# An RWKV-7 / short-convolution step: key mixture from ScalarE's scaled shifted rows, x and first weights in halves, receptance and gate on 322 columns, no products with the zero state

## The chip, the core and the metric

The kernel runs on one NeuronCore of a Trainium2 chip. TensorE (PE) multiplies; VectorE (DVE), ScalarE (ACT) and GpSimd (POOL) work on tiles in on-chip memory; SyncE (SP) issues the DMAs. Each engine works through its own queue in order, and the queues meet at semaphores. The metric is the device time of one execution in microseconds (us).

## What is computed

One step of a two-layer decoder. Layer 0 mixes tokens with RWKV-7, layer 1 with a short gated convolution; each mixer stands between two half-weighted SwiGLU blocks. Tokens: 16 meta tokens, a prompt of 256, and 8 running sequences of 8 new tokens: T = 16 + 256 + 64 = 336 columns. The width is 1024. Cut to what matters:

```python
x = x + 0.5 * swiglu(rmsnorm(x, ffn_norm[0, 0]), w_gu[0, 0], w_down[0, 0])   # first block
h = rmsnorm(x, mix_norm[0])
prev = concat([shift0, h[:-1]])        # the token before; zero for the prompt, a state for each sequence
xr, xw, xk, xv, xa, xg = [h + (prev - h) * mu[c] for c in range(6)]
r, k, v = xr @ Wr, xk @ Wk, xv @ Wv                     # receptance, key, value
decay = exp(-exp(-softplus(-(w0 + tanh(xw @ w1) @ w2)) - 0.5))
a = sigmoid(a0 + (xa @ a1) @ a2);  g = sigmoid(xg @ g1) @ g2        # rate, gate
for t:  S = S * decay + (S @ -kk_t) b_t' + v_t k_t';  y_t = S @ r_t   # S is 0 at the prompt's start
o = (groupnorm(y) + bonus(r, k, v)) * g;  x = x + o @ Wo
# second block, then layer 1 (short convolution) with its two blocks, final rmsnorm
```

Layer 1 reads only the last two meta tokens, so from o on 322 columns (T - 14) are used, and still fewer in the last block. All tokens are needed for the state, hence 336 columns up to there.

## The kernel before

Activations lie with the width on partitions: a row tile is 128 channels by 336 tokens, and 8 of them (k or m = 0 to 7) make up x. Every fp32 product is made of three passes: a number is split into a rounded high half (ScalarE writes `whi`, `xhi`) and the rest (VectorE writes `wlo`, `xlo`), and PE adds w_hi x_hi, w_hi x_lo and w_lo x_hi. All weights come as a stream of slots of 1 MB (2048 columns), alternating between two raw buffers. For each slot SP loads `raw[par]` (L271 to L279), ScalarE makes the high half (`split_act`, L252), VectorE the low half (`split_dve`, L257), and PE multiplies by it (`pe_pair`, L339, in the blocks; `project`, L818, in the mixer). The raw buffer is loaded again when the low half is done; the high half is overwritten when PE has used the slot. A slot is 2 output tiles x 8 row tiles x 3 passes = 48 matmuls.

**Start** (L1825 to L1880). SP issues x whole, the vectors `vec` (norm scales, mu and so on), the first two slots, the constants. ScalarE and VectorE go through the 8 row tiles in turn with `res_act` (L310) and `res_dve`, `res_dve_after` (L282, L295): VectorE scales the tile, ScalarE squares it and rounds it to `xhi`, VectorE adds the square to `acc` and makes `xlo`. After three tiles the first slot is split. In block 0 PE runs the first slot, then the sum of squares over partitions (`norm_pe`, L321), then the second slot. `norm_act` (L327) makes the inverse root with Ln and Exp, each of which has its own table to load; VectorE multiplies each slot's gate and up parts by it, and PE's third slot waits for that (`scaled`, L357).

**Mixer.** `mix_pe` (L798), `mix_act` (L1203), `mix_pool` (L1459) and `mix_dve` (L1514) hold the order of each engine, written out by hand. VectorE makes the normalised rows `hc` (`normed`, L1543). GpSimd makes xx = prev - h tile by tile: the subtraction (L1464), the first column (L1465), the 8 columns that open a sequence (L1467). VectorE makes each mixture from xx and hc (`mixed`, L1526), ScalarE its high half (`x_hi_tile`, L1218), VectorE its low half (`low`, L1538). Slots 0 to 3 are the key (mixture XK), slot 4 the inner decay product with its outer weights, slot 5 the same for the rate, slots 6 to 9 the receptance (XR), slot 10 the inner gate product (XG), 11 to 14 the value (XV), slot 15 the gate's outer product. PE's groups of two PSUM banks are taken out by ScalarE (`evac`, L1231), and `open_group` waits for that. `t_lo` (`lora_low`, L1547) is the low half of the inner decay result, which PE needs for `out_w` (L858).

**Chunks** (`chain_pe`, L1032). The recurrence runs in chunks of 32 tokens, in the order 9, 10 (the sequences), then 0 to 8 (the prompt). For each chunk PE adds the state's part (`step_x`, L1066, 16 products), ScalarE copies the result to `xs`, PE solves (`step_u`, L1082), makes the state's new part (`step_s`) and the outputs (`read_out`, L1133: for a prompt chunk 16 products with the state and 16 with the solved rows). Chunk 0, third in order, starts from a state of zeros.

## Time and profile before

| | us |
|---|---|
| median of 3 runs (lowest, highest) | 1416.7 (1416.14, 1418.6) |
| the profiled execution | 1416.59 |
| its span in the trace | 1414.8 |

| engine | busy, us | share of the span |
|---|---|---|
| PE, matmuls | 1357.9 | 96% |
| VectorE | 856.3 | 61% |
| ScalarE | 588.1 | 42% |
| GpSimd | 23.6 | 2% |

Where the time lies in the span: block 0 from 14.9 to 261.6, the mixer to 579.9, then the second block, the short convolution's layer with its two blocks, and the end at 1414.8. A busy matmul overlaps the one before it, so a busy PE is not PE at its peak; the distance from one matmul's start to the next tells its pace. The granted clock (PEclk) is a share of 2.4 GHz. The bracket at the end of a timeline's row is the engine's idle time just before that instruction and what ended it; a line number is a line of the kernel, and several instructions in a row of a group are merged (x8).

### The profile page before, as it was taken

What the parts mean: (1) busy time and instruction counts of PE and PEld (TensorE: products, weight loads), DVE (VectorE), ACT (ScalarE), POOL (GpSimd) and SP (SyncE); (2) the same over time, 40 slices, a digit from 0 to 9 for tenths busy, and PEclk for the clock granted to TensorE, in tenths of its full rate; (3) what the DMA queues carried; (4) which work ended last, traced back from release to release, by engine and by line L of the source; (5) the groups of instructions that cost most, each with busy time, mean ns of one, the idle gap of its engine ahead of it and who ended that gap; (6) DMA issues with size and microseconds to landing.
All of it is one profiled execution on the core that took longest, in us unless ns stands there. A gap on an engine that the chain in (4) does not pass through costs nothing.

```text
span 1414.8 us, 28208 instructions
## 1 busy us (share of the span) xinstructions
PE 1357.9 (96%) x11574; PEld 1326.4 (94%) x11574; DVE 856.3 (61%) x1312; ACT 588.1 (42%) x776; POOL 23.6 (2%) x38
## 2 busy tenths in 40 slices
PE   5999999698999998999999999999999999999997
PEld 5999999687899886999999999999999999999996
DVE  5555544677996577755554455555547766555543
ACT  6333333376553434533333353333333345333332
POOL 0000000302000000000000000000000000000000
PEclk9999999899999999999999999999999999999999
DMA  6433344332342113344334444443444444444342
GB/s 232 145 129 141 130 143 140 123 121 71 93 149 85 38 47 114 136 148 146 146 126 153 164 152 148 148 148 122 144 166 137 147 147 149 148 148 148 123 146 97
DMA packets 44219, 188.96 MB, mean 134 GB/s; under 512 B 15888, under 2 KB 17296, under 8 KB 28016
## 3 DMA queue, kind: packets, MB, share of 16 engines
q1 hardware_dynamic: 44144, 187.89, 38.3%
q8 instruction: 56, 0.92, 0.3%
q14 instruction: 19, 0.16, 0.0%
HBM read 182.65 MB, written 5.22 MB: 133 GB/s over the span
## 4 chain that ended last, share of the span: by engine, by line
PE 92%; DVE 3%; ACT 2%; issue 1%; POOL 1%; DMA 0%; ACTq 0%; DVEq 0%; SPq 0%
PE psum L346 50%; PE psum L378 22%; PE psum L828 4%; PE psum L518 4%; PE psum L873 2%; PE psum L854 1%; DVE w_lo L260 1%; PE psum L963 1%; PE psum L947 1%; PE psum L1079 1%; PE psum L1112 1%; PE psum L1148 1%; ACT w_hi L255 1%; PE psum L1097 1%; PE psum L1161 1%
## 5 line engine op out<-in xcount | busy, mean ns | idle before, releaser
L260 DVE TENSOR_TENSOR w_lo<-w_raw,w_hi 128x2048 fp32r<-128x2048 f32 (+1 forms) x186 | 384.4, 2067 | 221.0 <-ACT w_hi L255 220.7
L346 PE MATMUL psum<-x_hi,w_hi 128*128 128x322 f32 (+2 forms) x1600 | 499.7, 312 | 16.5 <-DVE w_lo L260 16.5
L255 ACT ACTIVATE w_hi<-w_raw 128x2048 fp32r<-128x2048 f32 (+1 forms) x186 | 322.2, 1732 | 443.8 <-PE psum L346 226.9
L346 PE MATMUL psum<-x_hi,w_lo 128*128 128x322 f32 (+2 forms) x1600 | 500.5, 313 | 0.0
L346 PE MATMUL psum<-x_lo,w_hi 128*128 128x322 f32 (+2 forms) x1600 | 500.1, 313 | 0.0
L346 PEld LDWEIGHTS psum<-x_hi,w_hi 128*128 128x128 f32 x1600 | 303.9, 190 | 18.1 <-DVE w_lo L260 17.9
L346 PEld LDWEIGHTS psum<-x_hi,w_lo 128*128 128x128 f32 x1600 | 302.6, 189 | 0.0
L346 PEld LDWEIGHTS psum<-x_lo,w_hi 128*128 128x128 f32 x1600 | 301.7, 189 | 0.2
L378 PE MATMUL psum<-h_hi,w_lo 128*128 128x322 f32 (+2 forms) x704 | 219.9, 312 | 0.0
L378 PE MATMUL psum<-h_lo,w_hi 128*128 128x322 f32 (+2 forms) x704 | 219.3, 311 | 0.0
L378 PE MATMUL psum<-h_hi,w_hi 128*128 128x322 f32 (+2 forms) x704 | 218.9, 311 | 0.0
L378 PEld LDWEIGHTS psum<-h_hi,w_hi 128*128 128x128 f32 x704 | 133.4, 189 | 0.0
L378 PEld LDWEIGHTS psum<-h_hi,w_lo 128*128 128x128 f32 x704 | 132.8, 189 | 0.0
L378 PEld LDWEIGHTS psum<-h_lo,w_hi 128*128 128x128 f32 x704 | 132.6, 188 | 0.0
L401 ACT ACTIVATE h_hi<-tmp 128x322 f32 (+5 forms) x88 | 41.9, 476 | 205.9 <-DVE tmp L445 205.9
L439 DVE TENSOR_TENSOR tmp<-psum,rstd 128x322 f32<-128x322 f32 (+2 forms) x88 | 43.8, 497 | 111.3 <-PE psum L346 106.3
L447 DVE TENSOR_TENSOR h_lo<-tmp,h_hi 128x322 f32 (+5 forms) x88 | 43.8, 498 | 63.8 <-ACT h_hi L401 63.8
L287 DVE SCALAR_TENSOR_TENSOR x<-psum,x 128x322 f32<-128x322 f32 (+5 forms) x48 | 23.7, 494 | 68.2 <-PE psum L378 62.3
L828 PE MATMUL psum<-x_hi,w_hi 128*128 128x336 f32 x144 | 47.7, 332 | 10.4 <-DVE x_lo L1540 10.4
L828 PE MATMUL psum<-x_lo,w_hi 128*128 128x336 f32 x144 | 46.6, 323 | 0.0
L828 PE MATMUL psum<-x_hi,w_lo 128*128 128x336 f32 x144 | 46.4, 322 | 0.0
L445 DVE TENSOR_TENSOR tmp<-tmp,tmp 128x322 f32<-128x322 f32 (+2 forms) x88 | 43.2, 491 | 3.6 <-ACT tmp L399 3.6
(234 smaller groups left out, 1403.2 us busy)
## 6 DMA issues: line engine op xcount, KB each, us to landing
w_raw<-in_gu SPq DMA_DIRECT2D x88, 1024.0 KB, 4.7
w_raw<-in_down SPq DMA_DIRECT2D x64, 704.0 KB, 4.1
w_raw<-in_mix SPq DMA_DIRECT2D x16, 1024.0 KB, 4.8
w_raw<-in_scin SPq DMA_DIRECT2D x12, 1024.0 KB, 4.7
w_raw<-in_wo SPq DMA_DIRECT2D x4, 1024.0 KB, 4.8
w_raw<-in_scout SPq DMA_DIRECT2D x4, 1024.0 KB, 4.8
s<-in_wkv SPq DMA_DIRECT2D x8, 256.0 KB, 4.1
out_wkvs<-s SPq DMA_DIRECT2D x8, 256.0 KB, 2.0
```

The costliest lines, as they stand in the source:

```text
L255: act.activation(whi[par][:, :tiles * P], raw[par][:, :tiles * P], ACT.Copy).then_inc(hi_ready, 1)
L260: dve.tensor_tensor(wlo[par][:, :n], raw[par][:, :n], whi[par][:, :n].bitcast(F32), ALU.subtract).then_inc(lo_ready, 1)
L287: dve.scalar_tensor_tensor(out=x[:, m, c:], in0=ps[:, :T - c], scalar=alpha, in1=x[:, m, c:], op0=ALU.mult, op1=ALU.add).then_inc(x_new, 1)
L346: last = pe.matmul(PS[:, banks[j], :n], w[:, (2 * k + j) * P:(2 * k + j + 1) * P], v[:, k, :n], start=(k == 0 and i == 0), stop=(k == KT - ...
L378: last = pe.matmul(PS[:, 4 + par, :n], w[:, k * P:(k + 1) * P], v[:, kk, :n], start=(kk == 0 and i == 0), stop=(kk == FT - 1 and i == 2))
L401: act.activation(hhi[:, bass.ds(s, 1), :n], tmp[3][:, :n], ACT.Copy).then_inc(hhi_ready, 1)
L439: dve.tensor_tensor(tmp[0][:, :n], PS[:, 2 * par, :n], rstd[:, :n], ALU.mult).then_inc(gate_scaled, 1)
L445: dve.tensor_tensor(tmp[3][:, :n], tmp[1][:, :n], tmp[2][:, :n], ALU.mult).then_inc(h_ready, 1)
L447: dve.tensor_tensor(hlo[:, bass.ds(s, 1), :n], tmp[3][:, :n], hhi[:, bass.ds(s, 1), :n].bitcast(F32), ALU.subtract).then_inc(hlo_ready, 1)
L518: last = pe.matmul(PS[:, banks[j], :n], w[:, (2 * k + j) * P:(2 * k + j + 1) * P], v[:, k, :n], start=(k == 0 and i == 0), stop=(k == KT - ...
L828: last = pe.matmul(PS[:, b + j, shift:shift + T], w[:, (2 * k + j) * P:(2 * k + j + 1) * P], v[:, k, :], start=(k == 0 and i == 0), stop=( ...
L873: last = pe.matmul(PS[:, b + j, :T], w[:, (2 * k + j) * P:(2 * k + j + 1) * P], v[:, k, :], start=(k == 0 and i == 0), stop=(k == KT - 1 a ...
```

## The change

What it does:

- x is loaded in two halves of four row tiles, and the first slot in two halves of 1024 columns, in turn. ScalarE makes the first block's high halves directly as scaled copies of x, VectorE the low halves in one instruction; four tiles and half of the slot come first, then the other halves. Squares and their sum come after both. PE's first slot waits for the first half of the low weights and, halfway, for the second; the sum over partitions moves to the middle of the second slot.
- The Ln table is loaded by a one-column instruction before the norm is due: after the start's squares, and in block 0's last tile. It is no longer loaded in the mixer's norm.
- The key mixture becomes h (1 - mu) + mu prev. ScalarE writes mu prev into `tmp[0]`, `tmp[1]` (the shifted row, then the 8 columns from the state), VectorE adds h (1 - mu). GpSimd's xx is made later, after the fifth key low half, for the other five mixtures. PE runs slots 0 and 1 side by side: for each row tile both output tiles of slot 0 and the first of slot 1, then the second of slot 1.
- VectorE takes the decay mixtures in two groups of four with a split of weights between them, makes t_lo ahead of the receptance weights' low half, and ScalarE puts four of the receptance rows behind the root.
- Receptance, gate input, gate and the sums of r k run on columns 14 to 335.
- Chunk 0 has no `step_x` and no state part in `read_out`, and its new state is made without the addition.

The diff, cut to its core:

```diff
+        def first_row_hi(act, m):
+            act.wait_ge(rest_loaded, 16) if m >= XA_TILES else act.wait_ge(loaded, 16 * 2)
+            act.activation(xhi[:, m, :], x[:, m, :], ACT.Copy, scale=vec[:, m, V_NORM:V_NORM + 1]).then_inc(xhi_ready, 1)
+        def first_row_lo(dve, m):
+            dve.wait_ge(xhi_ready, m + 1)
+            dve.scalar_tensor_tensor(out=xlo[:, m, :], in0=x[:, m, :], scalar=vec[:, m, V_NORM:V_NORM + 1],
+                                     in1=xhi[:, m, :].bitcast(F32), op0=ALU.mult, op1=ALU.subtract).then_inc(xlo_ready, 1)
...
         def norm_act(act, norm, n):
-            if norm in (1, 6):
+            if norm == 6:
                 act.activation(spare[:, 0:1], con[:, K_ONES:K_ONES + 1], ACT.Ln)
...
+            if f == 0:
+                gu_slot(0, 0, fresh=True, halfway=lambda: pe_slot_wait(pe, gu))
+                gu_slot(0, 1, halfway=lambda: norm_pe(pe, 0, 0, n))
...
                 if last:
+                    if f == 0:
+                        act.activation(spare[:, 0:1], con[:, K_ONES:K_ONES + 1], ACT.Ln)
                     res_act(act, d["q"], m, par)
...
+            def keys():
+                pe_slot_wait(pe, MIXB)
+                b = (open_group(), open_group())
...
+                for k in range(KT):
+                    pe.wait_ge(xlo_ready, 8 * XK + k + 1)
+                    part(0, 0, k)
+                    last = part(0, 1, k)
+                    if k == KT - 1:
+                        last.then_inc(mix_out, 1)
+                    if k == 0:
+                        pe_slot_wait(pe, MIXB + 1)
+                    part(1, 0, k)
+                for k in range(KT):
+                    last = part(1, 1, k)
                 last.then_inc(mix_out, 1)
...
-                            last = pe.matmul(PS[:, b + j, :T], w[:, (2 * k + j) * P:(2 * k + j + 1) * P], v[:, k, :],
+                            last = pe.matmul(PS[:, b + j, C0:T], w[:, (2 * k + j) * P:(2 * k + j + 1) * P], v[:, k, C0:],
...
-            for s in range(4):
-                project(s, XK, s == 0, s == 3, PAD)
+            keys()
+            for s in (2, 3):
+                project(s, XK, False, s == 3, PAD)
...
-            project(10, XG, True, True)
+            project(10, XG, True, True, c0=C0)
...
-            chain_pe(pe, lambda m: lora_out(15, 0, (0, 1), tiles=(m, m + 2)))
+            chain_pe(pe, lambda m: lora_out(15, 0, (0, 1), tiles=(m, m + 2), c0=C0))
...
+                if i + 1 == POS[0]:
+                    last.then_inc(x_done, 1)
...
-                            pe.matmul(out, st[c % 2][rows, p, :], ar[rows, 1, p, c * C:c * C + C],
-                                      start=True, stop=False, skip_group_check=True)
+                            if c:
+                                pe.matmul(out, st[c % 2][rows, p, :], ar[rows, 1, p, c * C:c * C + C],
+                                          start=True, stop=False, skip_group_check=True)
...
-                step_x(i, 0)
-                step_x(i, 1)
+                if ORDER[i]:
+                    step_x(i, 0)
+                    step_x(i, 1)
...
-            x_hi(XK)
+            def prev_part(k):
+                mu = vec[:, k, V_MU + MU[XK]:V_MU + MU[XK] + 1]
+                act.wait_ge(hc_ready, k + 1)
+                if k >= 2:
+                    act.wait_ge(xg_ready, 8 * XK + k - 1)
+                act.activation(tmp[k % 2][:, 1:T], hc[:, k, :T - 1], ACT.Copy, scale=mu).then_inc(prev_main, 1)
+                act.wait_ge(prev_main, k + 1)
+                act.activation(tmp[k % 2][:, TP:T:STEPS], shin[:, SEQS * k:SEQS * k + SEQS], ACT.Copy,
+                               scale=mu).then_inc(prev_ready, 1)
+            prev_part(0)
+            prev_part(1)
+            for k in range(KT):
+                x_hi_tile(XK, k)
+                if k + 2 < KT:
+                    prev_part(k + 2)
...
-            for k in range(KT - 1):
+            for k in range(4):
                 x_hi_tile(XR, k)
...
-            x_hi_tile(XR, KT - 1)
             act.wait_ge(kk_max, 1)
             act.activation(tmp[3][0:HEADS, :T], tmp[3][0:HEADS, :T], ACT.Sqrt).then_inc(kk_root, 1)
+            for k in range(4, KT):
+                x_hi_tile(XR, k)
...
         def mix_pool(pool):
...
+            pool.wait_ge(hc_ready, KT)
+            pool.wait_ge(xlo_ready, 8 * XK + 5)
...
+                    pool.tensor_tensor(xx[:, k, 1:], hc[:, k, :T - 1], hc[:, k, 1:], ALU.subtract).then_inc(xx_all, 1)
...
         def mix_dve(dve):
+            link(dve, dve.tensor_scalar(omk[:, :, :], vec[:, :, V_MU + MU[XK]:V_MU + MU[XK] + 1], -1.0, 1.0,
+                                        ALU.mult, ALU.add))
+            dve.memset(tmp[0][:, 0:1], 0.0)
+            link(dve, dve.memset(tmp[1][:, 0:1], 0.0))
             norm_dve(dve, 1, T)
...
-                dve.wait_ge(xx_ready, k + 1)
-                mixed(XK, k)
+                dve.wait_ge(prev_ready, k + 1)
+                if k:
+                    dve.wait_ge(xlo_ready, 8 * XK + k - 1)
+                dve.scalar_tensor_tensor(out=mixture(XK, k), in0=hc[:, k, :], scalar=omk[:, k, :], in1=tmp[k % 2][:, :T],
+                                         op0=ALU.mult, op1=ALU.add).then_inc(xg_ready, 1)
                 if k:
                     low(XK, k - 1)
...
-            for k in range(KT):
+            dve.wait_ge(xx_ready, 1)
+            for k in range(4):
                 mixed(XW, k)
             split(2)
+            dve.wait_ge(xx_ready, 2)
+            for k in range(4, KT):
+                mixed(XW, k)
+            split(3)
             for k in range(KT):
                 mixed(XA, k)
-            split(3)
             split(4)
...
-            split(6)
             dve.wait_ge(kk_ss, PAIRS)
             dve.tensor_scalar(tmp[3][0:HEADS, :T], PS[0:HEADS, 6, :T], 1e-24, None, ALU.max).then_inc(kk_max, 1)
             lora_low(0, 0)
-            for k in range(KT - 1):
+            split(6)
+            for k in range(4):
                 low(XR, k)
             lora_low(1, 1)
-            low(XR, KT - 1)
+            for k in range(4, KT):
+                low(XR, k)
...
-            dve.memset(st[0][:], 0.0).then_inc(st_ready, 1)
...
-            sp.dma_start(x[:], x_dram).then_inc(loaded, 16)
+            sp.dma_start(x[:, :XA_TILES], x_dram[:, :XA_TILES]).then_inc(loaded, 16)
             sp.dma_start(vec[:], vec_dram).then_inc(loaded, 16)
-            load_slot(sp, "gu0", 0)
+            sp.dma_start(raw[0][:, :HALF], gu_dram[0][0][:, :HALF]).then_inc(first_full, 16)
+            sp.dma_start(x[:, XA_TILES:], x_dram[:, XA_TILES:]).then_inc(rest_loaded, 16)
+            sp.dma_start(raw[0][:, HALF:], gu_dram[0][0][:, HALF:]).then_inc(raw_full[0], 16)
             load_slot(sp, "gu0", 1)
...
+            for m in range(XA_TILES):
+                first_row_hi(act, m)
+            act.wait_ge(first_full, 16)
+            act.activation(whi[0][:, :HALF], raw[0][:, :HALF], ACT.Copy).then_inc(first_hi, 1)
+            for m in range(XA_TILES, KT):
+                first_row_hi(act, m)
+            act.wait_ge(raw_full[0], 16)
+            act.activation(whi[0][:, HALF:], raw[0][:, HALF:], ACT.Copy).then_inc(hi_ready, 1)
+            first_square(act, 0)
+            first_square(act, 1)
             split_act(act, 0, 1, BIG, slot_used, 2)
+            for m in range(2, KT):
+                first_square(act, m)
+            act.wait_ge(con_loaded, 16 * 3)
+            act.activation(spare[:, 0:1], con[:, K_ONES:K_ONES + 1], ACT.Ln)
             ffn_act(act, 0)
```

## Rows read from the trace of the kernel before

**Rows 1.** The page, chain that ended last: shares of the span by engine.
```profile
PE 92%; DVE 3%; ACT 2%; issue 1%; POOL 1%; DMA 0%; ACTq 0%; DVEq 0%; SPq 0%
```

**Rows 2.** The chain in order of time (start us, us, what): blocks of matmuls.
```profile
14.91 9.98 PE psum L346 x48
...
25.46 155.26 PE psum L346 x1008
...
587.57 150.18 PE psum L346 x1008
```

**Rows 3.** Timeline of PE (start us, us, engine, line, operation): first key matmul.
```profile
273.62 0.62 PE L828 MATMUL psum<-x_hi,w_hi 128*128 128x336 f32 x1 [9.55 <-DVE x_lo L1540]
```

**Rows 4.** Waits of PE: us in total, times, longest us.
```profile
PE psum L863 <- DVE t_lo L1549: 2.8, 1, 2.8
PE psum L873 <- DVE w_lo L260: 2.3, 1, 2.3
```

**Rows 5.** The chain in order of time, 323 to 330: out_w.
```profile
323.43 3.38 PE psum L863 x12
...
328.93 0.92 PE psum L863 x6
```

**Rows 6.** DMA issues, first 32 us: count, KB each, us from issue to landing.
```profile
x<-in_x SPq DMA_DIRECT2D x1, 1344.0 KB, 5.5
...
vec<-in_vec SPq DMA_DIRECT2D x1, 96.0 KB, 5.6
```

**Rows 7.** Timeline, all engines, first 30 us.
```profile
10.64 1.89 ACT L255 ACTIVATE w_hi<-w_raw 128x2048 fp32r<-128x2048 f32 x1
```

**Rows 8.** Stretches (length; busy PE, PEld, DVE, ACT, POOL; PEclk, DMA share, GB/s).
```profile
8.00:9.00 1.00, 0.00 (x0) 0.00 (x0) 0.96 (x3) 0.49 (x3) 0.00 (x0) 1.00 0.97 410
...
279.00:280.00 1.00, 1.00 (x6) 0.88 (x5) 1.00 (x3) 0.17 (x1) 1.00 (x2) 0.75 0.00 0
```

**Rows 9.** Timeline of ScalarE, the mixer's first part and the third chunk.
```profile
262.15 0.48 ACT L315 ACTIVATE tmp<-x 128x336 f32<-128x336 f32 x1 [3.62 <-DVE x L287]
...
264.45 1.28 ACT L329 ACT_TABLE_LOAD   x1
...
267.60 0.48 ACT L333 ACTIVATE rstd<-ms 128x336 f32<-128x336 f32 x1
...
287.68 0.95 ACT L1245 ACTIVATE ar<-psum,vec 128x336 f32<-128x336 f32 x2
...
293.24 1.92 ACT L255 ACTIVATE w_hi<-w_raw 128x2048 fp32r<-128x2048 f32 x1 [3.90 <-PE psum L828]
...
326.05 1.84 ACT L1239 ACTIVATE sw<-psum,vec 128x336 f32<-128x336 f32 x4
...
464.65 0.38 ACT L1434 ACTIVATE y_hi<-psum 128x256 fp32r<-128x256 f32 x1 [0.56 <-PE psum L1148]
```

**Rows 10.** Timeline of VectorE, the mixer's first part.
```profile
264.47 2.29 DVE L260 TENSOR_TENSOR w_lo<-w_raw,w_hi 128x2048 fp32r<-128x2048 f32 x1 [1.29 <-ACT w_hi L255]
...
275.74 1.05 DVE L1534 SCALAR_TENSOR_TENSOR tmp<-xx,vec,hc 128x336 f32<-128x336 f32 x1
...
277.61 1.04 DVE L1534 SCALAR_TENSOR_TENSOR tmp<-xx,vec,hc 128x336 f32<-128x336 f32 x1
...
285.03 3.92 DVE L1534 SCALAR_TENSOR_TENSOR mixed_w<-xx,vec,hc 128x336 f32<-128x336 f32 x8
...
313.91 0.50 DVE L1540 TENSOR_TENSOR x_lo<-mixed_a,x_hi 128x336 fp32r<-128x336 f32 x1
...
322.89 0.49 DVE L1549 TENSOR_TENSOR t_lo<-tmp,t_hi 128x336 fp32r<-128x336 f32 x1
```

**Rows 11.** Timeline of GpSimd: one subtraction of the shifted row.
```profile
273.50 1.05 POOL L1464 TENSOR_TENSOR xx<-hc 128x335 f32<-128x335 f32 x1
```

**Rows 12.** The chain in order of time, third chunk: step x, first read-out piece.
```profile
464.61 1.01 PE psum L1079 x32
...
469.32 0.14 PE psum L1144 x4
```

## What the change will do to the time: the prediction

> **What bounds the kernel now.** I read the page first: TensorE (PE) carries 92% of the chain that ended last [rows 1], so only two things shorten the run: fewer or cheaper matmuls, and less of the time in which PE stands still. The chain, PE's timeline and its waits then show where it stands still. (a) The first matmul starts at 14.91 [rows 2], after the low half of the first weights. (b) Between the first feed-forward block and the key projection PE waits 9.55 us for the first low half of the key mixture and starts at 273.62 [rows 3]. (c) Ahead of the decay projection it waits 2.8 us [rows 4] and then runs 12 matmuls in 3.38 us [rows 5], at half pace. Elsewhere a matmul of 336 columns comes every 155.26 / 1008 = 0.154 us [rows 2]. The profiled execution took 1416.6 us for a span of 1414.8, and the median of the runs is 1416.7; I make the sum against 1416.6.
>
> **A. The start.** Before, x and its scales land at 0.73 + 5.5 = 6.2 and 1.17 + 5.6 = 6.8 (issue, and issue to landing [rows 6]); then three rows are squared, scaled and split before the weights' high half starts at 10.64 (1.89 us) [rows 7] and their low half (2.29 us for one such [rows 10]) behind it. Now four rows and half of the first weights come first. At about 410 GB/s [rows 8], leaving half of x (688 thousand bytes) for later saves 1.7 us, so x and scales land near 5.1, and the half weights (524 thousand bytes, 1.3 us) near 6.3. ScalarE makes four scaled high halves at 0.42 us from start to start (two such copies overlap to 0.95 [rows 9]): 5.1 to 6.8. A half-size high half, estimated at 1.05 (half of 1.89 and a fixed part), ends at 7.9; the low half of it, 1.2, at 9.1; PE starts near 9.3, a gain of **5.6 us**.
> What comes after is late enough to be hidden: the second half is split by 12.5, while PE's first 24 matmuls last until about 15; the squares end near 19, and their sum is needed near 23. The first slot should take 9.98 us as before (48 matmuls, of which 48 x 0.154 = 7.4 at full pace [rows 2]), the second 7.4 and the norm's 0.56. The inverse root then stands at 25.9 and the gate is scaled at 26.8, 0.5 us ahead of the third slot at 27.3. That is the thinnest cover here; beyond it each later us costs a us. The two additional DMA issues stand on SP's queue ahead of the second weights and the constants, which nobody needs before 11. Bounds: if nothing lands earlier, the shorter order alone gives 9.1 (old landing of the first weights) + 1.05 + 1.2 = 11.4, a gain of 3.5; with landings half a us earlier than I think, 6.1.
> The Trainium skill ("DMA: Bandwidth & Descriptors", section Anatomy of one DMA) gives every DMA a fixed cost of about 2 us, which speaks against halves if it were paid by each in turn. The scales landed 0.56 us after x [rows 6]: here it overlaps.
>
> **B. The key mixture.** Three pieces.
> The Ln table load (1.28 us at 264.45) moves into the stage before, where ScalarE waits 3.62 us for x [rows 9]. The weights' high half still ends at 264.45, so the inverse root ends 1.4 us sooner, at 266.7 and not 268.08 [rows 9]. But VectorE is in its w_lo split until 266.76 [rows 10], and the new one-minus-mu and two memsets with their waits follow, about 0.25: the first normalised row starts at 267.0, not at 268.1. That is 1.1.
> Then each tile went through GpSimd (1.05 us and two small writes [rows 11]) and a mixture that took 1.05 us beside it, not 3.92 / 8 = 0.49 [rows 10]; the first matmul came 5.5 us after the first row. Now: row 0 until 267.3; ScalarE's shifted scaled row 0.48, a wait for itself and an 8-column write, 0.3, until 268.1; mixture until 268.7; high half until 269.3; VectorE has a row and a mixture in between, so the low half ends at 270.4 and PE starts at 270.45. After that VectorE spends 0.48 + 0.48 + 0.42 = 1.4 us on a tile (0.49, 0.50 [rows 10], less their overlap), ScalarE 1.25.
> Third, PE had 6 matmuls per tile and waited between tiles. Now it has 9, 2.5 us at half pace and 1.39 at full, so VectorE stays ahead. Before, the granted clock rose from 0.50 (the 1.2 GHz level) to 1.00 (2.4) near 279.5 [rows 8], 5.9 us after the first matmul. PE will have stood for 6 us again, so I take the same 5.9: 21 matmuls in them and 75 x 0.154 = 11.55 give the end of the first two slots at 287.9. Before, ScalarE was released by the second slot at 293.2 [rows 9].
> The third slot's weights can be split only when the first slot is done, after 69 of the 96 matmuls (283.75); 1.92 [rows 9] + 2.29 [rows 10] and the semaphores make 288.1, so 0.2 is given back. Gain **5.1 us**. GpSimd's subtractions now begin after the fifth low half (276) and last to about 285.5, beside three low halves, some copies and four decay mixtures on VectorE; even at 1.05 us each these end near 285.6, when the weights' high half is ready. With that cover gone every us is PE's. Bounds: 3.8 (clock back a us later, 0.8 more of collision) to 5.9 (clock back after 4.5 us).
> The Trainium skill ("ScalarE: Activation LUTs", section What ACT_TABLE_LOAD costs) puts a switch at about 2.7 us, a drain included. Here the load shows 1.28 [rows 9]. By the page the root would come 2.8 sooner, but VectorE's split would still hold the first row at 267.0: the same sum.
>
> **C. The order before the decay projection.** Before, VectorE did the receptance weights' low half (2.2 us) ahead of t_lo, which ended at 323.38 [rows 10]. Now t_lo ends at 321.2 on the same scale. PE then does out_w twice (1.85 us at full pace), waits for x_lo until 323.85, does two receptance tiles until 325.7 and stands until ScalarE has taken the first decay group. That starts at 326.05 [rows 9] with either order (the table loads and copies are the same work): 327.05 against 328.93 [rows 5]. Gain **1.9 us**, if the clock holds. It fell before, after a standstill of 2.8 us [rows 4]; the new order has three shorter ones, of 0.6, 0.8 and 1.35. Bounds: 0 (it falls here too) to 2.2.
>
> **D. 322 columns for 336** in receptance (192 matmuls), gate input (48) and gate (48): 150.18 / 1008 = 0.149 for 0.154 [rows 2], 288 x 0.005. PE is the bound there except around the weights' low halves, which move along. Gain **1.5 us**, bounds 0.8 to 1.8.
>
> **E. The zero state.** 16 products of step x (1.01 us) and 16 of the read-out (eight pieces of 0.12) go [rows 12]. The second is PE time, 0.94. The first is partly a wait: ScalarE copies y (from 464.65 [rows 9]) before xs, so step u can start at 465.45, not at 464.61, against 465.7 before; with its second half it ends 0.5 sooner. VectorE loses two additions of 0.42 and keeps up. Gain **1.4 us**, bounds 0.9 to 2.0.
>
> The end of the mixer and the three later blocks are unchanged and move along. Sum: 5.6 + 5.1 + 1.9 + 1.5 + 1.4 = 15.5; 1416.6 - 15.5 = **1401.1 us**.
>
> **Rivals.**
> 1. The clock falls in C after all: PE does only 24 matmuls between 320.6 and 327. For it: 2.8 us of standstill did it before. Against: the longest single standstill is 1.35 us, well under the shortest after which it fell, 2.3 at L873 [rows 4]. C is worth 0: 1403.0.
> 2. Halves don't land sooner; A is 3.5: 1403.2. In its dearer form each transfer pays a fixed part in turn, 5.5 - 3.4 of bytes = 2.1 us for x [rows 6, 8]: the half weights land at 10.2, PE starts at 12.6, A is 2.3: 1404.4. For: no row shows two half transfers. Against: x and scales land 0.56 apart.
> 3. VectorE, busy beside GpSimd and with the same work in less time, eats D and brings the third slot's weights 2 us late: 1404.6.
> 4. Slower: the ring of ScalarE and VectorE. A shifted row waits for the mixture two tiles back, that one for a low half, and ScalarE waits for its own write. If a round cost r per tile for 1.4, PE would pay about 8 (r - 1.4): from r = 3.4 us this eats all 15.5, and at 3.8 the time is 1420. The nearest row is the old ring through GpSimd, 1.87 a tile (from 275.74 to the next mixture at 277.61) [rows 10]. Little speaks for it.
> 5. The change doesn't do what it says: square or copy needs another table, the early Ln is replaced and loaded again, B loses 1.0: 1402.1. Against: the square at 262.15 follows Silu's table without a load [rows 9].
>
> **How the numbers follow.** Chances: forecast 0.50, rival 1 0.18, rival 2 0.14 (0.04 of it the dearer form), rival 3 0.10, rival 5 0.04, rival 4 0.02, more than forecast (upper bounds) 0.02. The upper bounds sum to 18.0, 1398.6; two of rivals 1 to 3 together give about 1405.5. So 1398.5 to 1405.5. A measurement of this kernel can tell about 0.2%, 2.8 us, from no change; to fall within that the change must lose 12.7 of its 15.5 us. Faster 0.96, same 0.02, slower 0.02.
>
> **What would show it.** A: first matmul at 9.3 (8.8 to 11.4) behind a split of half size. B: no table load between the weights' high half and Ln; first key matmul 3.4 us after the first row, no wait over 0.5 us up to the third slot, GpSimd beside the running matmuls. C: out_w right behind t_lo, granted clock 1.00 through to the rate groups. D: 0.149 between receptance matmuls. E: step u right behind ScalarE's xs in the third chunk. Wrong it would be if PE, once started, waits for VectorE in the key phase, or if the first block's third slot waits for the scaled gate.

## The result, and the profile after

The changed kernel takes 1398.68 us (1397.73 to 1399.43) for 1416.97 of the kernel before on the same chip: a ratio of 0.9869, 95% interval 0.9852 to 0.9886. Timed a second time (after_again, below) it gave 1399.15 (1398.69 to 1400.4) and 0.9884 (0.9869 to 0.9899). The forecast was 1401.1, its range from 1398.5. By the first ratio (0.9869 x 1416.7 = 1398.1) the gain is 3 us above the forecast and 0.4 outside the range, by the second (1400.3) 1 us above it. The profiled execution took 1399.4 us for a span of 1397.6; the spans differ by 17.2 us where the sum has 15.5.

The page of after: PE's busy time, and the shares of the chain that ended last [rows 1].

```profile
PE 1350.7 (97%) x11510; PEld 1319.6 (94%) x11510; DVE 853.0 (61%) x1306; ACT 594.4 (43%) x794; POOL 19.6 (1%) x25
...
PE 93%; DVE 3%; ACT 2%; issue 1%; DMA 0%; ACTq 0%; DVEq 0%; SPq 0%
```

The timeline of after at the start (start us, us, engine, line, operation, and in brackets the idle time before it with what ended it), which answers to [rows 6, 7]: four scaled rows, half a high part, half a low part, first matmul.

```profile
5.01 1.97 ACT L273 ACTIVATE x_hi<-x,vec 128x336 fp32r<-128x336 f32 x4 [3.01 <-DMA vec<-in_vec]
...
6.89 1.04 ACT L1963 ACTIVATE w_hi<-w_raw 128x1024 fp32r<-128x1024 f32 x1
7.96 1.23 DVE L1995 TENSOR_TENSOR w_lo<-w_raw,w_hi 128x1024 fp32r<-128x1024 f32 x1 [0.26 <-ACT w_hi L1963]
...
9.24 0.65 PE L378 MATMUL psum<-x_hi,w_hi 128*128 128x336 f32 x1 [9.24 <-DVE w_lo L1995]
```

PE's waits in after from the end of the first block to the seventh receptance slot (us in total, times, longest), which answer to [rows 3, 4].

```profile
PE psum L885 <- DVE x_lo L1637: 6.6, 1, 6.6
PE psum L941 <- DVE w_lo L265: 2.4, 1, 2.4
PE psum L355 <- DVE acc L332: 1.7, 1, 1.7
PE psum L931 <- ACT sw L1313: 1.4, 1, 1.4
PE psum L941 <- DVE x_lo L1637: 0.6, 1, 0.6
PE psum L931 <- DVE t_lo L1646: 0.6, 1, 0.6
PE psum L872 <- DVE w_lo L265: 0.2, 1, 0.2
```

Once the key products have begun, PE waits 0.2 us until the third slot (L872), as forecast. Ahead of the decay projection 2.8 us have become 0.6 + 0.6 + 1.4. The 2.4 at L941 is the seventh receptance slot's wait for its weights' low half; it was 2.3 before.

Stretches of both traces (length; busy time of PE, PEld, DVE, ACT, POOL with instructions; granted clock, DMA share, GB/s). After: the first key matmuls and the rest of the first two key slots, C, the seventh slot, the first centring products of the group norm, its spreads. Then before: the seventh slot, the centring products and the spreads.

```profile
264.91:268.32 3.41, 3.41 (x12) 3.41 (x13) 3.41 (x8) 3.27 (x9) 0.00 (x0) 0.50 0.10 36
268.32:281.83 13.51, 13.28 (x86) 13.00 (x84) 13.20 (x23) 7.09 (x15) 8.47 (x11) 0.99 0.00 1
309.70:316.30 6.60, 4.12 (x25) 3.62 (x25) 6.60 (x14) 6.51 (x12) 0.00 (x0) 1.00 0.38 144
330.90:334.31 3.41, 3.41 (x21) 3.22 (x22) 3.32 (x8) 3.38 (x5) 1.69 (x2) 1.00 0.67 235
514.00:517.40 3.40, 3.32 (x9) 1.93 (x10) 1.02 (x3) 1.98 (x5) 0.00 (x0) 0.54 0.86 309
527.39:530.89 3.50, 3.50 (x8) 2.07 (x9) 2.86 (x7) 0.47 (x1) 0.00 (x0) 0.58 0.53 178
```

```profile
343.49:346.90 3.41, 3.41 (x14) 3.19 (x15) 2.55 (x6) 3.38 (x5) 1.69 (x2) 0.63 0.68 228
532.10:535.50 3.40, 3.18 (x13) 1.65 (x14) 1.38 (x3) 2.15 (x6) 0.00 (x0) 1.00 0.84 305
544.20:547.40 3.20, 3.10 (x8) 1.73 (x9) 2.62 (x6) 0.47 (x1) 0.00 (x0) 0.74 0.57 146
```

In the same time the seventh slot gets 21 instructions done after and 14 before: its clock is 1.00 and not 0.63. The group norm has gone the other way: 0.54 at the centring products, where before had 1.00. At the spreads the clock falls in both.

So the 17.2 us, stretch by stretch, from the starts of PE's rows in both traces:

| stretch | before | after | won | forecast |
|---|---|---|---|---|
| start, and first block to its end | 264.06 | 258.31 | 5.75 | A 5.6 |
| to the decay and rate inner products | 43.68 | 38.50 | 5.18 | B 5.1 |
| from there to the third decay group | 21.02 | 19.48 | 1.54 | C 1.9 |
| to the first chunk products (seventh slot in it) | 122.24 | 119.40 | 2.84 | D 1.5 |
| chunks, to the first centring product | 81.2 | 78.4 | 2.8 | E 1.4 |
| group norm, to the second block | 47.5 | 48.9 | -1.4 | 0 |
| the rest | 835.1 | 834.6 | 0.5 | 0 |

A, B and C came as forecast within 0.4. Three rows want a cause: D with 1.3 too much, E with 1.4 too much, and a group norm that nobody touched and that lost 1.4.

### The profile page after: what moved, and what is told of

It reads as the page before. It is cut to its first block, busy times and chain, and to the rows that moved or that the text cites. A ratio compares the mean times of both kernels' runs of the same rounds, so it can differ in the third digit from the quotient of the medians.

```text
span 1397.6 us, 28079 instructions
## 1 busy us (share of the span) xinstructions
PE 1350.7 (97%) x11510; PEld 1319.6 (94%) x11510; DVE 853.0 (61%) x1306; ACT 594.4 (43%) x794; POOL 19.6 (1%) x25
## 4 chain that ended last, share of the span: by engine, by line
PE 93%; DVE 3%; ACT 2%; issue 1%; DMA 0%; ACTq 0%; DVEq 0%; SPq 0%
PE psum L378 51%; PE psum L417 23%; PE psum L872 4%; PE psum L559 4%; PE psum L941 2%; PE psum L885 1%; DVE w_lo L265 1%; PE psum L922 1%; PE psum L1032 1%; PE psum L1016 1%; PE psum L1221 1%; PE psum L1184 1%; ACT w_hi L260 1%; PE psum L1148 1%; PE psum L1234 1%
## 5 line engine op out<-in xcount | busy, mean ns | idle before, releaser
L480 DVE TENSOR_TENSOR tmp<-psum,rstd 128x322 f32<-128x322 f32 (+2 forms) x88 | 43.7, 497 | 109.3 <-PE psum L378 105.5
L559 PE MATMUL psum<-o_hi,w_hi 128*128 128x322 f32 (+1 forms) x128 | 41.3, 323 | 1.7 <-DVE tmp L634 1.3
L481 DVE TENSOR_TENSOR tmp<-psum,rstd 128x322 f32<-128x322 f32 (+2 forms) x88 | 42.8, 486 | 0.0
L438 ACT ACTIVATE tmp<-tmp 128x322 f32<-128x322 f32 (+2 forms) x88 | 40.2, 457 | 0.0
```

What stands on the lines that cost most here:

```text
L438: act.activation(tmp[1][:, :n], tmp[0][:, :n], ACT.Silu).then_inc(act_ready, 1)
L480: dve.tensor_tensor(tmp[0][:, :n], PS[:, 2 * par, :n], rstd[:, :n], ALU.mult).then_inc(gate_scaled, 1)
L481: dve.tensor_tensor(tmp[2][:, :n], PS[:, 2 * par + 1, :n], rstd[:, :n], ALU.mult).then_inc(scaled, 1)
L559: last = pe.matmul(PS[:, banks[j], :n], w[:, (2 * k + j) * P:(2 * k + j + 1) * P], v[:, k, :n], start=(k == 0 and i == 0), stop=(k == KT - ...
```

## The experiments

Each kernel is the changed one (or, where named so, the one before) with one edit. The table gathers what is used below: first matmul; first 12 matmuls of the seventh receptance slot, start to start; the chunks, from the first product of the states behind the gate to the first centring product; the group norm, from there to its spreads; the span. Slot 7 runs to the start of the thirteenth product there; the expectations count to the end of the twelfth, which makes 2.03 of 2.18 and 3.03 of 3.46.

| kernel | first matmul | slot 7, first 12 | chunks | group norm | span |
|---|---|---|---|---|---|
| before | 14.91 | 3.46 | 81.2 | 12.03 | 1414.8 |
| before_again | 14.71 | 3.34 | 80.3 | 12.04 | 1414.4 |
| fill_before | 14.71 | 2.25 | 81.8 | 13.29 | 1415.2 |
| after | 9.24 | 2.18 | 78.4 | 13.31 | 1397.6 |
| after_again | 9.55 | 2.18 | 77.8 | 13.32 | 1397.2 |
| fill_after | 9.28 | 2.18 | 78.4 | 13.28 | 1397.9 |
| late_start | 10.96 | 3.69 | 76.2 | 12.04 | 1399.8 |
| undo_E | 9.26 | 3.56 | 82.1 | 12.04 | 1402.6 |
| undo_C | 9.35 | 2.92 | 76.8 | 12.21 | 1398.6 |
| undo_D | 9.27 | 2.26 | 76.9 | 13.26 | 1398.2 |
| whole_loads | 11.46 | 3.67 | 76.4 | 12.01 | 1400.3 |
| undo_Ln | 9.29 | 2.19 | 77.8 | 13.28 | 1398.6 |
| undo_K | 9.20 | 2.19 | 79.2 | 12.05 | 1398.5 |
| undo_B | 9.17 | 3.70 | 77.6 | 12.03 | 1401.3 |
| more_small | 9.19 | 2.18 | 85.3 | 13.31 | 1404.5 |
| fill_gn | 9.39 | 2.18 | 76.7 | 12.02 | 1394.4 |
| fill_key | 9.22 | 3.36 | 79.0 | 12.04 | 1399.6 |
| fill_all | 9.35 | 2.18 | 78.3 | 13.29 | 1397.6 |

### Is the gain at the seventh slot the change's own?

**after_again** and **before_again** alter nothing.

> The changed kernel once more, with nothing altered. In the one execution seen so far it gained 2.4 us between the seventh receptance slot and the first z product where the forecast has some 0.75, because the first 12 matmuls of that slot took 2.03 us and not 3.03, although PE stood before them just as long (2.4 us). Theory 1, the granted clock falls after such a standstill in some executions and not in others: median 1398 to 1399, single times spread over 1.5 to 2 us, and this execution may show the twelve matmuls at 3.0 and half clock there, or half clock at other standstills. Theory 2, the gain is fixed by the changed kernel (322 columns, other order ahead of it): the same 2.03 us again and times that agree within 0.5 us.

> The kernel before once more, with nothing altered. Theory 1 (the clock after a standstill of 2.3 to 2.8 us differs from execution to execution): the places where the granted clock falls need not be those of the first execution (the decay projection, the seventh receptance slot, the group norm); where it holds, the first 12 matmuls of the seventh slot take about 2.0 us for 3.03. Theory 2 (fixed by the kernel): it falls at the same three places, 3.03 again. Time 1416 to 1419 in both.

Both repeated their first trace: 2.18 again, and 3.34 for 3.46, at the same three places. That spoke for theory 2, a fixed property of each kernel. Keeping PE busy through the standstill, in both kernels, told otherwise. **fill_before**, **fill_after** (the first is shown; the other has 322 columns):

```
-            def receptance(slot, b, tiles):
+            def receptance(slot, b, tiles, tell=True):
...
-                    if k == KT - 1:
+                    if k == KT - 1 and tell:
...
-            receptance(6, open_group(), (7,))
+            receptance(6, open_group(), (7,), False)
+            b = open_group()
+            for _ in range(14):
+                last = pe.matmul(PS[:, b, 0:T], whi[0][:, 14 * P:15 * P], xhi[:, 7, 0:], start=True, stop=True)
+            last.then_inc(mix_out, 1)
...
             pe_slot_wait(pe, MIXB + 7)
-            b = open_group()
```

> The kernel before with 14 products of 336 columns (14 x 0.154 = 2.2 us at full pace) put into the 2.3 us in which PE stands ahead of the seventh receptance slot; their result is overwritten. Theory 1: PE is busy there, the clock stays at 1.00, the first 12 matmuls of the slot take about 1.9 us for 3.03, and where the clock fell before, 1.0 to 1.7 us are won: a median about 1 us below the kernel before. Theory 2 (columns, order): the slot starts and runs as before, 3.0 us for its first 12 matmuls, time unchanged.

> The changed kernel with 14 products of 322 columns (2.1 us) in the 2.4 us in which PE stands ahead of the seventh receptance slot; their result is overwritten. Theory 1: the clock is at 1.00 there in every execution; nothing is won against an execution in which it held anyway, up to 1.6 us against one in which it fell: median 0 to 1 us below the changed kernel. Theory 2: no difference at all.

In the kernel before, the first 12 matmuls went from 3.46 to 2.25, and the rest of the way to the first z product from 24.83 to 24.44: 1.6 us won with the old columns and the old order. Theory 2 is out for before: neither the columns nor the order is needed. But the time didn't follow (ratio 1.0005, 0.9996 to 1.0014): the group norm took 13.29 for 12.03, and the chunks 0.6 more. fill_after changed nothing at the slot, where the clock was full anyway, and its time (1400.34, ratio 0.9891, 0.9876 to 0.9906) is no better than the changed kernel's.

### What decides it: when the standstill comes

**late_start** moves everything:

```
+            act.wait_ge(loaded, 16 * 2)
+            for m in range(3):
+                act.activation(xhi[:, 0, :], x[:, 0, :], ACT.Copy, scale=vec[:, 0, V_NORM:V_NORM + 1]).then_inc(late, 1)
+                act.wait_ge(late, m + 1)
             for m in range(XA_TILES):
                 first_row_hi(act, m)
```

> The changed kernel with three idle copies (about 0.55 us each with the wait behind it) on ScalarE ahead of the first one, so that everything starts some 1.6 us later and nothing else differs. Theory 3: whether the granted clock falls after a standstill depends on when the standstill comes, and is otherwise the same in every execution. Then other steps change by more than the shift: the first 12 matmuls of the seventh receptance slot with the rest of that slot take some 1.6 us more (first 12 at 3.0 for 2.2) as in the kernel before, and the group norm's stretch from the first centring product to its spreads goes from 13.3 back to 12.0, as in the kernel before; total 1.5 to 2.5 us above the changed kernel. Rival: the clock is tied to the instructions (a standstill of this length at this place drops it or doesn't): every step behind the start is as in the changed kernel, and the total is 1.6 us above it.

The two stretches went as theory 3 has it: slot 7 paid again, 3.69 (3.54 by the expectation's count, for 3.0), and the group norm was back at 12.04. The total, 1401.78 (1399.29 to 1402.5; ratio 0.9887, 0.9871 to 0.9904), is 2.6 above after_again for a shift of 1.4 to 1.7, just over the 1.5 to 2.5 forecast, but the intervals overlap: it settles nothing, the stretches do. One thing it didn't name: PE kept half pace for longer at the start. These are its stretches at the seventh slot and at the centring products (columns as above).

```profile
334.57:338.00 3.43, 3.43 (x13) 3.43 (x14) 2.54 (x6) 3.40 (x6) 1.69 (x2) 0.51 0.68 229
...
517.00:520.40 3.40, 3.19 (x13) 1.66 (x14) 1.39 (x3) 2.15 (x6) 0.00 (x0) 1.00 0.88 304
```

0.51 for 1.00 at the slot, 1.00 for 0.54 at the centring products: the two places have changed roles, and nothing there was edited.

"Otherwise the same in every execution" does not hold, though. undo_E (below) and undo_Ln have the same instructions as after between the key products and the seventh slot, and start within 0.05 us of it; the slot came later in both, by 1.35 and 1.7 us, and paid in one. Here is PE's timeline of undo_E, then of undo_Ln, at the slot.

```profile
332.25 0.64 PE L941 MATMUL psum<-x_hi,w_hi 128*128 128x322 f32 x1 [2.38 <-DVE w_lo L265]
332.69 0.47 PE L941 MATMUL psum<-x_lo,w_hi 128*128 128x322 f32 x1
332.96 0.47 PE L941 MATMUL psum<-x_hi,w_lo 128*128 128x322 f32 x1
```

```profile
332.64 0.41 PE L939 MATMUL psum<-x_hi,w_hi 128*128 128x322 f32 x1 [2.38 <-DVE w_lo L265]
332.90 0.31 PE L939 MATMUL psum<-x_lo,w_hi 128*128 128x322 f32 x1
333.05 0.31 PE L939 MATMUL psum<-x_hi,w_lo 128*128 128x322 f32 x1
```

The same standstill of 2.38 us, at the same place to 0.4 us; behind it a matmul every 0.27 us in one and every 0.15 in the other. So neither the length of the standstill nor its place in the program decides, but its place against something that the kernel doesn't set. Nor is it the chip: the chip that ran undo_E also ran undo_D, where the clock held, and the one that ran undo_Ln also ran undo_B, where it fell. The Trainium skill ("TensorE: Matmul & The Clock Gate", Part 1) says as much: what watches PE's activity runs freely and doesn't begin with the kernel. The runs agree as far as they go; what the watcher counts is in no trace.

The table shows what follows. In the fifteen traces without idle products at slot 7, the slot paid in eight, and all eight have the short group norm; of the seven where it didn't, five have the long one (13.3), and only undo_K and fill_gn have neither. All three with idle products there have the long one. A fall that is spared at one place mostly comes at the other, for about the same 1.3 us.

### What each part is worth: undone one by one

**whole_loads** (A's transfers):

```
...
-            sp.dma_start(x[:, :XA_TILES], x_dram[:, :XA_TILES]).then_inc(loaded, 16)
+            sp.dma_start(x[:], x_dram).then_inc(loaded, 16)
...
+            load_slot(sp, "gu0", 0)
...
-            act.wait_ge(first_full, 16)
+            act.wait_ge(raw_full[0], 16)
```

> The changed kernel with x and the first weights each loaded in one transfer again; the order on ScalarE and VectorE and the two half splits stay. Forecast (its lower bound for A): x and scales land at 6.8, the weights at 9.1, half a high part 1.05 and half a low part 1.2 behind it: first matmul at 11.4 for 9.24 to 9.55, 2.1 us later. Rival 2 of the forecast (halves don't land sooner, only the order counts): first matmul at 9.3 to 9.6 as now. Behind the start nothing should change by itself; the rest of the run is read stretch by stretch, since a later start can move the granted clock's falls.

The timeline of whole_loads at the start:

```profile
6.61 1.97 ACT L273 ACTIVATE x_hi<-x,vec 128x336 fp32r<-128x336 f32 x4 [4.60 <-DMA vec<-in_vec]
...
9.09 1.06 ACT L1961 ACTIVATE w_hi<-w_raw 128x1024 fp32r<-128x1024 f32 x1 [0.51 <-DMA w_raw<-in_gu]
...
10.18 1.23 DVE L1993 TENSOR_TENSOR w_lo<-w_raw,w_hi 128x1024 fp32r<-128x1024 f32 x1 [0.88 <-ACT w_hi L1961]
...
11.46 0.65 PE L378 MATMUL psum<-x_hi,w_hi 128*128 128x336 f32 x1 [11.46 <-DVE w_lo L1993]
```

Weights at 9.09 (forecast 9.1), first matmul at 11.46 (11.4). Halves do land sooner, by 1.6 us for x, and of A's gain at the start the transfers are worth 2.2 us, the order the other 3.5 (14.91 - 11.46). Rival 2 is out in both forms. The fixed part of about 2 us that the Trainium skill ("DMA: Bandwidth & Descriptors", Anatomy of one DMA) gives a DMA is stated there for the path through GpSimd; these were issued by SyncE. Such a part is not paid in turn here: half the weights, asked for after half of x and the scales, were there by 6.89. The time, 1402.27 (1398.61 to 1404.98), also holds the dearer slot 7 (3.67).

**undo_Ln**, **undo_K**, **undo_B** (the pieces of B; undo_B has undo_K's edit too, and the old order of the decay mixtures). Each was executed once, so that only their stretches are read:

```
-            if norm == 6:
+            if norm in (1, 6):
...
-                    if f == 0:
-                        act.activation(spare[:, 0:1], con[:, K_ONES:K_ONES + 1], ACT.Ln)
```

> The changed kernel with the load of the logarithm's table back behind the weights' high half, ahead of the inverse root. Forecast: the first normalised row 1.1 us later, the stretch from the end of the first block to the first key matmul 7.6 to 7.7 for 6.59. Rival: VectorE's split of the weights holds the row in any case, 6.6 to 6.8 again.

```
-            keys()
-            for s in (2, 3):
-                project(s, XK, False, s == 3, PAD)
+            for s in range(4):
+                project(s, XK, s == 0, s == 3, PAD)
```

> The changed kernel with the four key slots done one after the other (6 matmuls per tile as the mixture comes, then the second slot); the mixture's new way stays. Forecast: PE waits for each tile (VectorE 1.4 us per tile, 8 x 1.4 = 11.2 for the first slot, 7.4 for the second): from first key matmul to the third slot 18.8 us for 16.9, 1.9 more; the third slot's weights come with time to spare. Rival: PE keeps up anyway and the order is worth nothing (16.9 again).

```
...
-                dve.wait_ge(prev_ready, k + 1)
...
+                dve.wait_ge(xx_ready, k + 1)
+                mixed(XK, k)
...
+                pool.wait_ge(hc_ready, k + 1)
...
```

> The changed kernel with the key mixture by GpSimd's differences again and the key slots one after the other; the early table load stays. Forecast: first key matmul 5.5 us behind the first normalised row for 3.65, and 19.4 from there to the third slot for 16.9: 4.3 us more up to the third slot (forecast for this part without the table load 4.0). Rival: the gain came from the order of the slots alone, then no more than without the interleaving (1.9).

The early table load is worth 1.2 us at the first key matmul (7.78 for 6.59; 1.1 forecast). Mixture and order together: 8.11 for 6.59 and 19.36 for 16.93, 3.9 us up to the third slot (4.3 expected), of which the inner products keep 3.7. The order alone misses its expectation: 17.90 for 16.93, 1.0 and not 1.9. The reason is in PE's waits of undo_K in the key phase:

```profile
PE psum L872 <- DVE x_lo L1636: 7.3, 2, 6.6
```

Beside the 6.6 us ahead of the first key matmul there is one more wait, of 0.7. At half pace 6 matmuls take 6 x 0.28 = 1.7 us, longer than VectorE's 1.4 per tile, so PE keeps itself back while the clock is low, and only the tiles behind its rise come too slowly.

**undo_C**, **undo_D**:

```
...
+            split(6)
             lora_low(0, 0)
-            split(6)
-            for k in range(4):
+            for k in range(KT - 1):
                 low(XR, k)
             lora_low(1, 1)
```

> The changed kernel with the old order ahead of the decay projection (VectorE splits the receptance weights before it makes t_lo; ScalarE the old order of copies). Forecast: PE waits 2.8 us ahead of out_w instead of 0.6, and the third decay group starts 1.9 us later, if the clock stays at 1.00. Rival: the wait of 2.8 us drops the clock as in the kernel before, and the first 12 matmuls take 3.4 us; the third decay group starts in any case when ScalarE has taken the first, so that at most 1.3 to 1.6 us are lost to the seventh slot, the difference between the two traces. Total 1400 to 1401.

```
...
-                            last = pe.matmul(PS[:, b + j, C0:T], w[:, (2 * k + j) * P:(2 * k + j + 1) * P], v[:, k, C0:],
+                            last = pe.matmul(PS[:, b + j, :T], w[:, (2 * k + j) * P:(2 * k + j + 1) * P], v[:, k, :],
...
-            project(10, XG, True, True, c0=C0)
+            project(10, XG, True, True)
```

> The changed kernel with 336 columns again in receptance, gate input and gate. Forecast: 288 x 0.005 = 1.5 us (0.8 to 1.8) more, spread over the three stages: 0.9 over the receptance slots, 0.25 over the gate input, 0.25 over the gate. The seventh slot starts no later than 0.2 us behind the changed kernel's, so its clock should hold and its first 12 matmuls should take 2.2 us (2.3 with 336 columns). Rival: the 2.4 us won there in the traces came from the columns; then the stretch from that slot to the first z product grows by 2.4. Total 1400 to 1401.

undo_C has the old wait of 2.85 us back, with a granted clock of 0.60 behind it, and needs 20.98 to the third decay group for 19.48: C is worth 1.5, in the way of the rival, with the clock falling behind the wait. undo_D needs 121.04 from the third decay group to the chunks for 119.40, with slot 7 at 2.26: D is worth 1.6 (forecast 1.5), and the other 1.2 of the 2.84 are the clock's: the six traces with 322 columns in which slot 7 paid need 1.35 to 1.6 us more in this stretch than after. Their times (1400.5, 0.9866 to 0.9899; 1399.59, 0.9858 to 0.9891) can't be told from the changed kernel's: at this size only the stretches tell.

**undo_E**:

```
...
-                            if c:
-                                pe.matmul(out, st[c % 2][rows, p, :], ar[rows, 1, p, c * C:c * C + C],
-                                          start=True, stop=False, skip_group_check=True)
+                            pe.matmul(out, st[c % 2][rows, p, :], ar[rows, 1, p, c * C:c * C + C],
+                                      start=True, stop=False, skip_group_check=True)
...
-                if ORDER[i]:
-                    step_x(i, 0)
-                    step_x(i, 1)
+                step_x(i, 0)
+                step_x(i, 1)
...
+            dve.memset(st[0][:], 0.0).then_inc(st_ready, 1)
```

> The changed kernel with the products of the zero state put back (16 of step x, 16 of the read-out, the two additions, the memset). Forecast: the stretch from the first chunk matmul to the first centring product grows by 1.4 us (0.9 to 2.0) over the 77.8 to 78.4 of the changed kernel. Rival: by 2.8, the difference between the two kernels' traces there (81.2 and 78.4), in which something besides the 32 products would then hide. The group norm behind it may change with its clock. Total 1400 to 1402.

82.1 us in the chunks, 1403.8 in all (1402.24 to 1404.56; 0.9885 to 0.9919). The four traces with products of the zero state have 80.3 to 82.1 (mean 81.35), the thirteen others (more_small left out) 76.2 to 79.2 (mean 77.65): 3.7 apart, the rival's number and more, and something besides the products does hide in it. PE alone in after, then in undo_E: from the first step u to chunk 0's, from there to chunk 1's, to chunk 5's, to the first centring product (length, busy, instructions, granted clock, DMA share, GB/s):

```profile
442.44:450.08 7.64, 5.45 (x228) 1.00 0.12 19
450.08:457.06 6.98, 6.73 (x225) 1.00 0.11 27
457.06:486.91 29.85, 29.10 (x968) 1.00 0.18 51
486.91:514.08 27.17, 24.48 (x807) 1.00 0.16 50
```

```profile
445.18:453.13 7.95, 6.47 (x259) 1.00 0.12 21
453.13:460.73 7.60, 7.60 (x258) 1.00 0.13 36
460.73:493.42 32.69, 29.41 (x968) 1.00 0.16 47
493.42:520.48 27.06, 24.55 (x807) 1.00 0.16 50
```

The 32 products, 64 records, lie in the first two stretches. There undo_E has 1.9 us more of busy time and is 0.9 longer, since in after PE stands where step x was:

```profile
450.08 0.24 PE L1167 MATMUL psum<-xs,ttc 32*32 32x64 f32 x2 [0.79 <-issue]
```

ScalarE's first xs ends at 449.98, 0.1 ahead of it. The other 2.8 us lie in the third stretch, chunks 1 to 4, whose products are the same in both kernels. The other traces agree (mean, lowest to highest):

| from step u to step u | four with the products | thirteen without |
|---|---|---|
| first to chunk 0 | 7.97 (7.96 to 7.97) | 7.65 (7.64 to 7.65) |
| to chunk 1 | 7.82 (7.54 to 8.55) | 7.12 (6.52 to 8.07) |
| to chunk 5 | 32.09 (31.77 to 32.69) | 29.57 (28.56 to 30.40) |
| to the first centring product | 26.70 (26.20 to 27.06) | 26.56 (25.75 to 27.70) |

So the products are worth some 1.0 us where they stood, and 2.5 more are lost in chunks that the edit leaves alone. There, pauses of PE over 0.15 us for which the profile names no cause sum to 2.6 us on average with the products and to 0.4 without. One of them, in undo_E:

```profile
463.61 0.68 PE L1230 MATMUL psum<-uvs,kvm 64*64 64x64 f32 x15 [1.09 <-issue]
```

Over all chunks such idle time sums to 3.0 to 4.5 us in the four traces with the products, and to 1.5 to 3.8 (mean 2.6, the 0.79 above in it) in those without.

### Can the loss be kept away?

**more_small**, **fill_gn**, **fill_key**, **fill_all**:

```
+                        for _ in range(4 if c == 0 else 0):
+                            pe.matmul(out, uv_of(i)[rows, p, :], z[rows, 1, p, c, :], start=True, stop=True,
+                                      skip_group_check=True)
                         last = pe.matmul(out, uv_of(i)[rows, p, :], z[rows, 1, p, c, :],
```

> The changed kernel with the 16 products of the first chunk's read-out done five times over (64 products more, the same result). If such a product costs its PE time alone (16 of them are 32 records in 1.01 to 1.05 us, so 0.066 each), the stretch from the first chunk matmul to the first centring product grows by 4.2 us over the 76.2 to 79.2 (mean 77.6) of the kernels without products of the zero state. If each brings pauses with it, as the 32 products taken out by the change seemed to (3.8 us for 2.1 us of PE time), it grows by 7 to 8.

The stretch grew by 7.7, as the pauses would have it, but not through them: they sum to 2.6 as ever. The read-out of that chunk took 7.0 us for 1.1. Up to 459.5 five products took 0.38 us there, 0.075 each; then the clock fell, with PE busy all the time, and stayed low until 466.5 (length, busy, instructions, granted clock, DMA share, GB/s):

```profile
454.20:459.50 5.30, 5.30 (x145) 1.00 0.16 56
459.50:461.30 1.80, 1.80 (x30) 0.54 0.00 0
461.30:466.50 5.20, 5.20 (x128) 0.50 0.01 3
```

So that a small product brings a pause with it is not shown; why the kernels with the zero state have longer pauses stays open.

```
+            for _ in range(4):
+                pe.matmul(PS[:, 4, :NY], con[:, K_ONES:K_ONES + P], con[:, 0:NY], start=True, stop=True)
             pe.wait_ge(gn_inv, 1)
```

> The changed kernel with four idle products in full precision (some 0.7 us each, result overwritten) in the 3.0 us in which PE waits for the group norm's inverse root. If the clock's fall behind this standstill is what makes the stretch from the first centring product to ffn longer, the spreads of the group norm behind it run at full clock and 0.5 to 1.0 us are won there; the clock may still fall ahead of the centring products (13.3 for 12.0 us), which this edit leaves alone. Rival: the loss moves elsewhere or the spreads wait for something else: nothing won, or up to 0.5 us lost where the idle products end late.

```
             norm_pe(pe, 1, 1, T)
+            for _ in range(32):
+                last = pe.matmul(PS[:, 7, :T], xhi[:, 7, 0:P], xhi[:, 7, :], start=True, stop=True)
+            last.then_inc(filled, 1)
...
+                if k == KT - 1:
+                    act.wait_ge(filled, 1)
                 x_hi_tile(XK, k)
```

> The changed kernel with 32 idle products (32 x 0.154 = 4.9 us at full clock) in the 6.6 us between the first block and the first key matmul. If half clock at the first key matmuls is what holds the key phase (now 21 of the 69 matmuls behind the first one at half pace), the third slot starts earlier: VectorE's 1.4 us per tile is then the bound, first slot until 276.1, its weights' parts 1.9 + 2.3 behind, third slot at 280.4 to 280.6, so 16.9 becomes 15.6, 1.3 won. Rival: VectorE or the weights hold the phase as it is, 16.9; if the idle products end late, the first key matmul comes up to 1 us later.

> The changed kernel with the idle products of all three places (key mixture, seventh receptance slot, group norm's inverse root). If the clock's falls are what the three places lose, the gains add and no other place loses: 1.3 + (0 to 1.5) + (0.5 to 1.0), total 1395.5 to 1397.5 and times that spread less. Rival: a loss that is kept from one place turns up at another; total as the changed kernel, 1398.5 to 1400.

The spreads of fill_gn ran at 1.00 and took 3.0 us for 3.5, but from there to the second block it took 32.5 for 32.2: 0.1 won. Its profiled execution has no fall of the clock between the key phase and the end, and the smallest span of all, 1394.4, 3.2 below after; of these 1.7 come from the chunks and 1.3 from the centring products, which the edit leaves alone. Its four times run from 1396.19 to 1402.53 (0.9884, 0.9861 to 0.9906). In fill_key the clock was full from the first key matmul on, and the third slot came 16.8 us later for 16.9; its time is 1402.02 (1396.51 to 1402.75; 0.9888, 0.986 to 0.9915). PE now waited for the third slot's weights (first row; the second is the seventh slot, whose clock fell):

```profile
PE psum L876 <- DVE w_lo L265: 1.6, 1, 1.6
...
PE psum L945 <- DVE w_lo L265: 2.4, 1, 2.4
```

The rival was right, and VectorE is what holds. The first slot was done 1.5 us earlier (ScalarE's high half starts 11.15 us behind the first key matmul for 12.63), but VectorE was in its four decay mixtures, beside GpSimd's differences, and began the low half 1.4 us after the high half was ready. The high half, the mixtures, the low half in fill_key:

```profile
277.34 1.92 ACT L260 ACTIVATE w_hi<-w_raw 128x2048 fp32r<-128x2048 f32 x1 [3.14 <-PE psum L889]
...
277.28 3.44 DVE L1637 SCALAR_TENSOR_TENSOR mixed_w<-xx,vec,hc 128x336 f32<-128x336 f32 x4
280.64 2.28 DVE L265 TENSOR_TENSOR w_lo<-w_raw,w_hi 128x2048 fp32r<-128x2048 f32 x1
```

fill_all ended at 1399.17 (0.9879, 0.9862 to 0.9896), the changed kernel's time, its group norm at 13.29. No version here is shown to beat the changed kernel.

## Why the prediction was nearly right, and where it failed

**A** held at the start: first matmul at 9.24 for 9.3, landings and splits as worked out. In the block behind it two things that no term of mine named cancel. The chain of after has there:

```profile
9.24 12.87 PE psum L378 x72
22.11 0.56 PE psum L355 x2
22.68 152.51 PE psum L378 x984
```

The first 72 products with the sum of squares took 13.4 us, 0.8 less than before (9.98 + 0.56 + 24 x 0.154 = 14.2), as the clock rose earlier. Then a matmul came every 152.51 / 984 = 0.155 us for 0.154, which costs 1.0. The same 984 products take 151.42 in undo_B, and 0.155 each in every other trace of the changed kernel; the cause is open.

**B** held as a sum (5.2; undone, 3.7 + 1.0, so that 0.4 is not found again) for partly other reasons. The first key matmul came 3.65 us after the first row for the 3.4 worked out. The clock was back 3.6 us behind it (268.5), where I took 5.9, so the third slot came 16.9 us after the first key matmul for 17.65; it waited 0.2. The interleaved order was over-valued (1.0 for 1.9 in undo_K).

**C** got 1.5 for 1.9. PE's waits were 0.6, 0.6 and 1.4 for 0.6, 0.8 and 1.35, and the clock held, so rival 1 did not come. ScalarE's first decay group came 0.15 later than I placed it, and I had measured from a row 0.16 late.

**D** was right for what it is, 1.6 undone for 1.5. What failed is its clause on the weights' low halves, "which move along". The wait did; its price did not. Moved 12.6 us earlier, the same standstill of 2.4 us cost nothing behind it where it had cost 1.2 to 1.6. I looked at the clock where the change shortened a standstill (C), and not where it only moved one.

**E** failed in size: 1.4 for 3.7 (2.8 between the two profiled executions). What I had worked out is the smaller part and came near: 0.3 us where step x was (0.5 forecast, and the wait for xs that I halved it for is there, 0.79), 0.7 at the read-out (0.94). The step that failed is what the sum puts at nothing: that the chunks behind stay as they were. Chunks 1 to 4 became 2.5 us shorter with none of their products altered, mostly through pauses of PE that no row of mine had. Their cause is open.

**The mixer's end "moves along"** failed as D's clause did, the other way: the group norm lost 1.3. The two clock terms (+1.3 and -1.4) cancel, which is luck, so the forecast total was short by E's 1.4 and 0.3 elsewhere: 15.5 + 1.4 + 0.3 = 17.2. The slow end of the range was added up short: rivals 1 and 3 together make 1406.5, rivals 2 and 3 1406.7, and not 1405.5.

Rivals 3 to 5 did not come: GpSimd's differences beside VectorE held up no slot in after (in fill_key they did), the ring kept 1.4 us per tile over the first five, and no table was loaded twice.

## What to carry to other kernels

A change that only moves a stage can change what its standstills cost; where one is as long as those after which the clock fell in a trace, its price belongs into the range on both sides. To size an edit of 1 to 3 us, compare stretches of traces, several of each kind, and not totals: here the totals of kernels that differ by 1.5 us of work are the same. In a long stream of small products, look at the parts behind an edit as well: here 2.5 of 3.7 us came from chunks that it did not touch.

## What the runs showed of the hardware

- The same wait of 2.38 us was followed by half clock (0.27 us a matmul) in undo_E and by full clock (0.15) in undo_Ln, with the same instructions ahead of it from the key products on and 0.4 us between their places.
- The rise at the start differs as well: after did 12 matmuls in its first 3.26 us and 31 in the next 4.50, while late_start did 21 in its first 6.04.
- PE's pauses with no named cause in the chunks recur at fixed places of its instruction stream: counted in matmul records from the first step u, the larger ones of before stand at 596, 845, 1096 and 1346, 250 apart; in fill_before, with 14 products more ahead of them, at 582, 1083 and 1333. Their lengths vary from run to run (0 to 1.1 us).
- The traces hold a hint at their cause. The page of after lists a queue of its own for instructions:

```profile
q8 instruction: 55, 0.90, 0.3%
```

In the chunks it moves a packet of 16 KB about every 4 us, one for some 120 matmul records. Over all 18 traces 60 pauses are longer than 0.15 us, leaving out one of 0.31 that is the same in each and the 0.79 above. Of these, 55 end 1.2 to 1.6 us after such a packet landed, where 9% of all matmul records there lie as close behind one. That speaks for a wait for instructions; no run alters their supply, so it is not shown.
- In more_small the granted clock fell from 1.00 to half in the midst of the read-out, with PE busy for 5.30 of the 5.30 us ahead of the fall.
